# Stick-breaking attention: the score matmuls and the value matmuls of two heads issued in turn

## The chip, the cores and the metric

The kernel runs on one core of a Trainium2 chip. The metric is the device time of one execution in microseconds (us); the time given for a kernel is the median of its runs. Engines are called by the names of the profile: PE is TensorE's matrix multiplication, PEld its weight loads, ACT is ScalarE, DVE is VectorE, POOL is GpSimd, SP is SyncE.

## What is computed

The program runs a whole transformer block (stick-breaking attention, retention, feed-forward) and a second block behind it. The change lies in the stick-breaking attention: 16 heads of 64 dimensions over 512 positions, in blocks of 128.

```python
z = jnp.einsum('bhtd,bhsd->bhts', qb, kb).astype(jnp.float32) * scale
mask = s_pos[None, :] < t_pos[:, None]
log_1m_beta = jnp.where(mask, jax.nn.log_sigmoid(-z), 0.0)
after = lax.cumsum(log_1m_beta, axis=3, reverse=True) - log_1m_beta
log_a = jax.nn.log_sigmoid(z) + after
a = jnp.where(mask, jnp.exp(log_a), 0.0)
outs.append(jnp.einsum('bhts,bhsd->bhtd', a.astype(v.dtype), vb))
```

## The kernel before

The 16 heads are worked through as eight pairs. A pair's two heads share the 128 partitions: head 0's 64 dimensions lie in partitions 0 to 63, head 1's in 64 to 127. Scores and probabilities of a head are held as the four causal strips of a 512 x 512 triangle, `TRI_W` = 512, 384, 256 and 128 columns wide, 1280 columns in all, at the offsets `TRI_AT`; `TRI_ORDER` takes them as 0, 1, 3, 2.

Each engine has one program, written out by hand in order; engines meet only by semaphores. A `Count` such as `own["prob_ready"]` keeps how far an engine has counted, and `.next(n)` waits until the semaphore has gone n further. The first and the last pair are written out, the six between run in a loop of three turns with two pairs each.

What TensorE does in a pair, in order (`pair` in the tensor block, line 1731):

- Scores (L1742). For each strip three matmuls, since q and k are split into a high and a low part: hi x hi, hi x lo, lo x hi. Contraction is over 64 rows, so a head's matmuls use one row half of the array. Head 0 writes `zp[0]`, which is `aux` banks 0 to 2, head 1 writes `zp[1]`, banks 3 to 5. Each head ends with a `z_ready`. Before a head's first score matmul, TensorE waits for that head's `prob_ready` of the pair before, since ScalarE reads the probabilities out of the same PSUM region.
- Values of the pair before (`values`, L1712): for each head four fp32 matmuls with 64 weight columns. Head 0 writes partitions 0 to 63 of an `acc` bank, head 1 partitions 64 to 127 of the same bank, so each uses a column half of the array.
- A weight tile (`tile`, L1598 to L1600, 24 matmuls of 512 columns): the q projection of the next pair.
- `log_a(0)` (L1721, L1724, L1726): adds the cumulative sums onto `zp[0]` by matmuls with triangles of -1. It waits for `sp_split`, which VectorE gives with `sp_lo[0]`.
- A second tile, the k projection of the next pair.
- `log_a(1)`, the same for head 1; it waits for `sp_lo[1]`.

In the last pair a tile of the gate stands in place of the first one and none in place of the second. Behind it follow the last pair's values.

What ScalarE does in a pair (its helper `f`, so all rows have L495): abs and exp of head 0's scores into `sp[0]` (after `z_ready`), ln, then abs and exp of head 1, `osb_hi` (evicts the values), `sp_hi[0]`, ln of head 1, `sp_hi[1]`, a split of a weight unit and `qt_hi`, `prob[0]` (exp, after log_a(0)), a split and `kt_hi`, `prob[1]` (exp, after log_a(1)). VectorE adds `max(z, 0)` (L1037), masks (L1044) and subtracts `sp_hi` to give `sp_lo` (L1048). DMA and GpSimd feed the weight ring and are not touched.

Of the kernel before, what the change touches and what calls it, by code (L numbers as in the profile page):

```python
# [44 lines left out]
NB = T // P  # L45
# [5 lines left out]
SB_DIM = 64  # L51
# [25 lines left out]
TRI_AT = (0, 512, 1024, 896)  # L77
TRI_W = tuple(T - P * j for j in range(NB))
TRI = sum(TRI_W)
TRI_ORDER = (0, 1, 3, 2)  # L80
# [119 lines left out]
def build_program(nc, dram):  # L200
    ctx = ExitStack()
    with ctx:
# [3 lines left out]
        def put(name, shape, dt=F32, where=None):  # L206

            size = int(np.prod(shape[1:])) * (2 if dt == BF16 else 4)
            size = (size + 31) // 32 * 32
            offset = at[0] if where is None else where  # L210
            if where is None:
                at[0] += size
            return nc.alloc_sbuf_tensor_at(name, list(shape), dt, offset=offset), offset + size
# [33 lines left out]
        def overlay(start, *specs):  # L247

            out, o = [], start
            for name, shape, dt in specs:  # L250
# [11 lines left out]
        qt_hi, qt_lo, kt_hi, kt_lo = [put(n, (P, T), F32R, where=o)[0]  # L262
                                      for n, o in zip(("qt_hi", "qt_lo", "kt_hi", "kt_lo"), qk_at)]
# [61 lines left out]
        def bank(t):  # L325
            b = t.slot(2)
            return acc[:, b * T:(b + 1) * T]

        def sem(name):
            return ctx.enter_context(nc.semaphore(name))  # L330
# [4 lines left out]
        S = {n: sem(n) for n in (  # L335

            "dve_step", "act_step", "pool_step",
            "decay_free", "decay_loaded", "consts_loaded", "x_loaded", "tables_loaded", "consts_ready", "stored",
            "ada0_loaded0", "ada0_loaded1", "ada0_loaded2", "ada0_loaded3", "ada1_loaded", "ada_used",
            "ada_ready", "c_ready_act",  # L340
            "sq_ready", "stat_ready", "root_ready", "recip_ready", "rs_ready", "res_ready", "rsq_ready", "rsq_used",
            "hs_ready", "hrecip_ready", "glogit_ready", "tap_ready", "tap_used", "normed", "norm_hi", "x_ready",
            "v_ready", "z_ready", "log_ready", "sp_ready", "sp_hi_ready", "sp_split",
# [1238 lines left out]
        def _(pe):  # L1582
            own = {n: Count(pe, S[n]) for n in S}
# [4 lines left out]
            def wait_bank(t):  # L1588

                if t.i is not None or t.c >= 2:  # L1590
                    pe.wait_ge(acc_free[t.slot(2)], t.div(2).val())
# [34 lines left out]
            def tile(u, t, hi, lo, width=T, extra=0):  # L1626

                wait_bank(t)
                wh, wl = weights(u)
                for k in range(KT):  # L1630
                    if extra and k == KT - 1:

                        weights(u + extra)
                    m = three(bank(t)[:, 0:width], wt(wh, k), wt(wl, k), hi[:, k, :], lo[:, k, :], k == 0, k == KT - 1)
                m.then_inc(unit_used, 1 + extra)
# [68 lines left out]
            def values(t):  # L1704

                wait_bank(t)
                own["vp_ready"].next()
                for h in range(2):
                    r = slice(h * SB_DIM, (h + 1) * SB_DIM)
                    for j in range(NB):  # L1710
                        a, w = TRI_AT[j], TRI_W[j]
                        m = M(bank(t)[r, j * P:T], vp[:, j, r], prob[h][:, a:a + w], start=j == 0, stop=j == NB - 1)  # L1712
                m.then_inc(S["tile_done"], 1)

            def log_a(h):

                own["sp_split"].next()
                for j in TRI_ORDER:
                    a, w = TRI_AT[j], TRI_W[j]
                    for part in (sp_hi[h], sp_lo[h]):  # L1720
                        M(zp[h][:, a:a + w], negtri_r[:], part[:, a:a + w], start=False, stop=False, skip_group_check=True)  # L1721
                        for l in range(j + 1, NB):
                            b, v = TRI_AT[l], TRI_W[l]
                            M(zp[h][:, a + w - v:a + w], negone_r[:], part[:, b:b + v],  # L1724
                              start=False, stop=False, skip_group_check=True)
                    m = M(zp[h][:, a:a + P], ident_b[:], mask_b[:], start=False, stop=True, skip_group_check=True)  # L1726
                m.then_inc(S["log_a_ready"], 1)
# [2 lines left out]

            def pair(u, t, first, last):
                own["qk_ready"].next(2)
                for h in range(2):
                    if not first:

                        own["prob_ready"].next()
                    r = slice(h * SB_DIM, (h + 1) * SB_DIM)
                    for j in TRI_ORDER:
                        a, w = TRI_AT[j], TRI_W[j]

                        for n, (k, q) in enumerate(((kt_hi, qt_hi), (kt_hi, qt_lo), (kt_lo, qt_hi))):
                            m = M(zp[h][:, a:a + w], k[r, j * P:(j + 1) * P], q[r, j * P:T], start=n == 0 and j != 3,  # L1742
                                  stop=n == 2, skip_group_check=True)
                    m.then_inc(S["z_ready"], 1)
                if not first:
                    values(t)
                    t = t + 1
                if last:

                    tile(gate0, t, x_hi, x_lo)  # L1750
                else:
                    tile(u, t, x_hi, x_lo)
                log_a(0)
                if not last:
                    tile(u + 1, t + 1, x_hi, x_lo)
                log_a(1)

            pair(At(10), At(2), True, False)
            with loop(pe, 3, [(own["qk_ready"], 4), (own["vp_ready"], 2), (own["prob_ready"], 4),
                              (own["sp_split"], 4)]) as i:  # L1760
                for s in range(2):
                    pair(At(U0["sb_qk"] + 4 + 2 * s, i, 4), At(4 + 3 * s, i, 6), False, False)
            pair(None, At(22), False, True)
            own["prob_ready"].next(2)
            values(At(24))

            tile(gate0 + 1, At(25), x_hi, x_lo)
# [11 lines left out]
            with loop(pe, RET_H, [(own["qk_rot"], 2), (own["rv_ready"], 4), (own["rsc_ready"], 1), (own["sq_ready"], 1), (own["recip_ready"], 1),  # L1779
# [8 lines left out]
                for j in TRI_ORDER:  # L1788
                    a, w = TRI_AT[j], TRI_W[j]
                    for k in range(RET_QT):  # L1790
                        m = M(aux[:, a:a + w], rk[:, k, j * P:(j + 1) * P], rq[:, k, j * P:T],
                              start=k == 0 and j != 3, stop=k == RET_QT - 1, skip_group_check=True)
# [3 lines left out]
                for e in range(RET_VT):  # L1796
                    t = t0 + 6 + e
                    wait_bank(t)
                    for j in range(NB):
                        a, w = TRI_AT[j], TRI_W[j]  # L1800
                        m = M(bank(t)[:, j * P:T], rv[:, j, e * P:(e + 1) * P], rsc[:, a:a + w],  # L1801
                              start=j == 0, stop=j == NB - 1)
# [104 lines left out]
            for c in range(NB):  # L1907
                m = nc.tensor.transpose(aux[:, 4 * T + c * P:4 * T + (c + 1) * P], gb[:, c * P:(c + 1) * P], ident)
# [57 lines left out]
            for c in range(NB):  # L1966
# [3 lines left out]
                for src, bk in ((vf, b), (kf, 2 + b)):  # L1970
                    for h in range(GDN_H):
                        m = nc.tensor.transpose(aux[:, bk * T + h * P:bk * T + (h + 1) * P],
                                                src[:, h, c * P:(c + 1) * P], ident)
# [49 lines left out]
            for c in range(NB):  # L2023
                vn, before = solve[:, 2 + c % 2, :], state[(c + 1) % 2]

                for h in range(GDN_H):
                    hh = slice(h * P, (h + 1) * P)
                    m = M(aux[:, T + h * P:T + (h + 1) * P], xt[:, c, hh], vb[:, c * T + h * P:c * T + (h + 1) * P],
                          start=h == 0, stop=c == 0, skip_group_check=True)
                if c:  # L2030
                    own["nwt_ready"].next()
                    own["s_ready"].next()
                    for h in range(GDN_H):
                        hh = slice(h * P, (h + 1) * P)
                        m = M(aux[:, T + h * P:T + (h + 1) * P], solve[:, c % 2, hh], before[:, hh], start=False, stop=True,
                              skip_group_check=True)
# [11 lines left out]
                for h in range(GDN_H):  # L2048
                    hh, out = slice(h * P, (h + 1) * P), aux[:, 3 * T + h * P:3 * T + (h + 1) * P]
                    m = M(out, vn[:, hh], att[c % 2][:, hh], start=True, stop=c == 0)  # L2050
                    if c:
                        m = M(out, before[:, hh], egr[:, h, c * P:(c + 1) * P], start=False, stop=True)
# [9 lines left out]
            for k in range(CFM_T):  # L2062
                m = M(rs, ones, cfy[:, k, :], start=k == 0, stop=k == CFM_T - 1)
# [220 lines left out]
```

## Time and profile before

| | |
|---|---|
| median of 3 runs (2405.4 to 2406.29) | 2405.63 us |
| span of the profiled execution | 2403.4 us |
| TensorE busy | 2154.4 us, 90% |
| weight loads busy | 1750.0 us, 73% |
| VectorE busy | 1154.8 us, 48% |
| ScalarE busy | 881.3 us, 37% |
| chain that ended last, by engine | PE 66%, DVE 24%, ACT 3%, issue 3% |
| L1712 (values) in that chain | 1% |

The profile shows one execution with its instructions on each engine. Its span goes from the first to the last instruction; the device time of a run has some 2 us around it. Busy time of TensorE is an upper view, since its matmuls are pipelined and overlap in the records; so the steps are measured from start to start. A number in brackets behind a timeline row is the idle time of the engine before it, and what ended it.

### The profile page before, as it was taken

What the parts mean: (1) busy time and instruction counts of PE and PEld (TensorE: products, weight loads), DVE (VectorE), ACT (ScalarE), POOL (GpSimd) and SP (SyncE); (2) the same over time, 40 slices, a digit from 0 to 9 for tenths busy, and PEclk for the clock granted to TensorE, in tenths of its full rate; (3) what the DMA queues carried; (4) which work ended last, traced back from release to release, by engine and by line L of the source; (5) the groups of instructions that cost most, each with busy time, mean ns of one, the idle gap of its engine ahead of it and who ended that gap; (6) DMA issues with size and microseconds to landing.
All of it is one profiled execution on the core that took longest, in us unless ns stands there. A gap on an engine that the chain in (4) does not pass through costs nothing.

```text
span 2403.4 us, 28555 instructions
## 1 busy us (share of the span) xinstructions
PE 2154.4 (90%) x10018; PEld 1750.0 (73%) x10018; DVE 1154.8 (48%) x1216; ACT 881.3 (37%) x1027; POOL 949.1 (39%) x426
## 2 busy tenths in 40 slices
PE   3999998999999998999998899667979878888997
PEld 3778877787877877888886677656768556666785
DVE  6054402354454555111113743897671478787613
ACT  3466632323232334444223444543342333333321
POOL 3321133243433343444444433664275134334441
PEclk9999999999999998999999999898899999999998
DMA  7211032342424222322231221000233012222331
GB/s 250 88 38 50 9 123 102 117 150 99 157 83 148 70 91 70 102 96 96 97 105 61 79 79 62 1 1 1 97 99 129 22 49 84 74 87 71 101 108 44
DMA packets 56225, 203.58 MB, mean 85 GB/s; under 512 B 6240, under 2 KB 6368, under 8 KB 55904
## 3 DMA queue, kind: packets, MB, share of 16 engines
q1 hardware_dynamic: 56160, 202.70, 25.0%
q8 instruction: 43, 0.70, 0.1%
q14 instruction: 22, 0.18, 0.0%
HBM read 200.57 MB, written 2.10 MB: 84 GB/s over the span
## 4 chain that ended last, share of the span: by engine, by line
PE 66%; DVE 24%; ACT 3%; issue 3%; DMA 1%; POOL 1%; DVEq 1%; SPq 0%; ACTq 0%; POOLq 0%
PE acc L1598 16%; PE acc L1600 16%; PE acc L1599 16%; DVE tn L1558 5%; DVE cfy L1344 2%; PE aux L1598 2%; PE aux L1599 2%; PE aux L1600 2%; DVE tn L1293 2%; DVE tn L1556 2%; PE acc L1801 1%; PE aux L1655 1%; DVE fin L958 1%; DMA ada<-in_ada 1%; PE acc L1712 1%
## 5 line engine op out<-in xcount | busy, mean ns | idle before, releaser
L449 POOL TENSOR_TENSOR w_lo<-raw,w_hi 128x1024 fp32r<-128x1024 f32 x324 | 801.4, 2480 | 1299.3 <-ACT w_hi L495 1298.5
L1598 PE MATMUL acc<-x_hi,w_hi 128*128 128x512 f32 x1544 | 621.6, 403 | 68.5 <-DVEq L946 52.7
L1600 PE MATMUL acc<-x_hi,w_lo 128*128 128x512 f32 x1544 | 608.5, 394 | 0.0
L1599 PE MATMUL acc<-x_lo,w_hi 128*128 128x512 f32 x1544 | 608.4, 394 | 0.0
L495 ACT ACTIVATE w_hi<-raw 128x1024 fp32r<-128x1024 f32 x324 | 339.8, 1059 | 608.7 <-PE acc L1600 489.0
L1598 PEld LDWEIGHTS acc<-x_hi,w_hi 128*128 128x128 f32 x1544 | 294.5, 191 | 159.2 <-issue 78.5
L1600 PEld LDWEIGHTS acc<-x_hi,w_lo 128*128 128x128 f32 x1544 | 293.9, 190 | 63.3
L1599 PEld LDWEIGHTS acc<-x_lo,w_hi 128*128 128x128 f32 x1544 | 294.8, 191 | 58.2
L495 ACT ACT_TABLE_LOAD x91 | 116.8, 1283 | 53.0 <-PE aux L1655 22.7
L1558 DVE SCALAR_TENSOR_TENSOR tn<-fin,cols,tn 128x512 f32<-128x512 f32 x88 | 128.3, 1458 | 13.1 <-DVE tn L1558 3.3
L473 POOL TENSOR_TENSOR cfy<-cfy,tn 128x512 f32<-128x512 f32 x70 | 99.5, 1421 | 72.3 <-ACT tn L495 68.9
L1205 DVE TENSOR_TENSOR ht<-acc,tn 128x512 f32<-128x512 f32 x22 | 15.2, 691 | 182.5 <-PE acc L1600 178.7
L976 DVE SCALAR_TENSOR_TENSOR adac<-ada,c_act,adac 128x1024 f32<-128x1024 f32 x42 | 61.9, 1474 | 68.7 <-DMA ada<-in_ada 67.4
L1598 PE MATMUL aux<-w_hi,x_hi 128*128 128x512 f32 x192 | 76.2, 397 | 6.5 <-DVE x_lo L1004 5.2
L1599 PE MATMUL aux<-w_lo,x_hi 128*128 128x512 f32 x192 | 75.9, 395 | 0.0
L1600 PE MATMUL aux<-w_hi,x_lo 128*128 128x512 f32 x192 | 75.7, 394 | 0.0
L1598 PE MATMUL acc<-g_hi,w_hi 128*128 128x512 f32 x176 | 69.8, 396 | 0.2 <-DVEq L946 0.2
L1599 PE MATMUL acc<-g_lo,w_hi 128*128 128x512 f32 x176 | 69.7, 396 | 0.0
L1599 PE MATMUL acc<-h_lo,w_hi 128*128 128x512 f32 x176 | 69.7, 396 | 0.0
L1598 PE MATMUL acc<-h_hi,w_hi 128*128 128x512 f32 x176 | 69.7, 396 | 0.0
L1600 PE MATMUL acc<-g_hi,w_lo 128*128 128x512 f32 x176 | 69.7, 396 | 0.0
L1600 PE MATMUL acc<-h_hi,w_lo 128*128 128x512 f32 x176 | 69.7, 396 | 0.0
(320 smaller groups left out, 3335.7 us busy)
## 6 DMA issues: line engine op xcount, KB each, us to landing
raw<-in_weights SPq DMA_DIRECT2D x324, 512.0 KB, 3.5
ada<-in_ada SPq DMA_DIRECT2D x48, 512.0 KB, 3.7
resid<-in_x SPq DMA_DIRECT2D x1, 2048.0 KB, 12.5
out<-resid SPq DMA_DIRECT2D x8, 256.0 KB, 2.0
decay<-in_tables SPq DMA_DIRECT2D x4, 256.0 KB, 3.5
memf<-in_mem SPq DMA_DIRECT2D x1, 1024.0 KB, 4.8
angles<-in_tables SPq DMA_DIRECT2D x1, 512.0 KB, 3.6
small<-in_small SPq DMA_DIRECT2D x1, 320.0 KB, 3.1
```

Of the source, the lines that this page charges most:

```text
L449: nc.gpsimd.tensor_tensor(w_lo[s][:], raw[s][:], w_hi[s][:].bitcast(F32), ALU.subtract).then_inc(lo_ready, 1)
L473: tap_used.own(nc.gpsimd.tensor_tensor(cfy[:, n, :], cfy[:, n, :], tn[:, tap_used.at.c % 2, :], ALU.add))
L495: return nc.scalar.activation(out, in_, func, **kw)
L958: (end or step).own(V.tensor_tensor(dst, bank(t), rs_sb, ALU.mult))
L976: return V.scalar_tensor_tensor(dst[:], w, c, dst[:], ALU.mult, ALU.add)
L1293: ins = V.scalar_tensor_tensor(y, x, w, y, ALU.mult, ALU.add)
L1344: step.own(V.scalar_tensor_tensor(y, x, w, y, ALU.mult, ALU.add))
L1556: ins = V.tensor_scalar(y, x, w, b, ALU.mult, ALU.add)
L1558: ins = V.scalar_tensor_tensor(y, x, w, y, ALU.mult, ALU.add)
L1598: M(out, a_hi, b_hi, start=first, stop=False)
L1599: M(out, a_hi, b_lo, start=False, stop=False)
L1600: return M(out, a_lo, b_hi, start=False, stop=last)
```

## The change

The heads' loops move to the inside. In `pair`, one score matmul of head 0 is followed by the same one of head 1; both `prob_ready` are waited for at once ahead of the first; each head's `z_ready` is given by its last matmul, the 23rd and the 24th of the pair. In `values`, a strip of head 0 is followed by the same strip of head 1. The matmuls are the same in number and shape.

```diff
-                for h in range(2):
-                    r = slice(h * SB_DIM, (h + 1) * SB_DIM)
-                    for j in range(NB):
-                        a, w = TRI_AT[j], TRI_W[j]
+                for j in range(NB):
+                    a, w = TRI_AT[j], TRI_W[j]
+                    for h in range(2):
+                        r = slice(h * SB_DIM, (h + 1) * SB_DIM)
                         m = M(bank(t)[r, j * P:T], vp[:, j, r], prob[h][:, a:a + w], start=j == 0, stop=j == NB - 1)
...
-                for h in range(2):
-                    if not first:
-
-                        own["prob_ready"].next()
-                    r = slice(h * SB_DIM, (h + 1) * SB_DIM)
-                    for j in TRI_ORDER:
...
+                if not first:
+
+                    own["prob_ready"].next(2)
+                for j in TRI_ORDER:
...
+                        for h in range(2):
+                            r = slice(h * SB_DIM, (h + 1) * SB_DIM)
                             m = M(zp[h][:, a:a + w], k[r, j * P:(j + 1) * P], q[r, j * P:T], start=n == 0 and j != 3,
                                   stop=n == 2, skip_group_check=True)
-                    m.then_inc(S["z_ready"], 1)
+                            if j == TRI_ORDER[-1] and n == 2:
+                                m.then_inc(S["z_ready"], 1)
```

TensorE's order before, from the start of a pair in the loop through the border of the two heads (`prob_ready` is ScalarE's exp of a head, `qk_ready` the split q and k; the shape counts output partitions by columns):

```order
L119 REGISTER_ALU [waits qk_ready]
L1742 MATMUL aux<-qt_hi_84,kt_hi_86 128x512 [waits prob_ready]
L1742 MATMUL aux<-qt_lo_85,kt_hi_86 128x512
...
L1742 MATMUL aux<-qt_lo_85,kt_hi_86 128x256
L1742 MATMUL aux<-qt_hi_84,kt_lo_87 128x256
L119 REGISTER_ALU
L1742 MATMUL aux<-qt_hi_84,kt_hi_86 128x512 [waits prob_ready]
L1742 MATMUL aux<-qt_lo_85,kt_hi_86 128x512
```

The same place in the changed kernel (x2 stands for head 0's matmul and head 1's behind it):

```order
L119 REGISTER_ALU [waits qk_ready]
L1742 MATMUL aux<-qt_hi_84,kt_hi_86 128x512 [waits prob_ready]
L1742 MATMUL aux<-qt_hi_84,kt_hi_86 128x512
L1742 MATMUL aux<-qt_lo_85,kt_hi_86 128x512 x2
L1742 MATMUL aux<-qt_hi_84,kt_lo_87 128x512 x2
L1742 MATMUL aux<-qt_hi_84,kt_hi_86 128x384 x2
```

The second wait, which stood between the heads, is now part of the first one, and the two heads' matmuls alternate.

TensorE's order before at the values, between the scores and the weight tile (`prob0` and `prob1` are the heads' probabilities, `spare` holds the values of v):

```order
L1712 MATMUL acc<-prob0_94,spare_78 64x512 [waits vp_ready]
L1712 MATMUL acc<-prob0_94,spare_78 64x384
L1712 MATMUL acc<-prob0_94,spare_78 64x256
L1712 MATMUL acc<-prob0_94,spare_78 64x128
L1712 MATMUL acc<-prob1_98,spare_78 64x512
L1712 MATMUL acc<-prob1_98,spare_78 64x384
```

The same place in the changed kernel:

```order
L1712 MATMUL acc<-prob0_94,spare_78 64x512 [waits vp_ready]
L1712 MATMUL acc<-prob1_98,spare_78 64x512
L1712 MATMUL acc<-prob0_94,spare_78 64x384
L1712 MATMUL acc<-prob1_98,spare_78 64x384
L1712 MATMUL acc<-prob0_94,spare_78 64x256
L1712 MATMUL acc<-prob1_98,spare_78 64x256
```

Head 1's first strip moves from the fifth place to the second. The programs of ScalarE, VectorE, GpSimd and SyncE stay as they were.

## Rows read from the trace of the kernel before

**Rows 1.** Stretches: start:end, length, busy us per engine, PEclk, DMA.

```profile
108.00:310.00 202.00, 195.51 (x1075) 158.42 (x1074) 88.10 (x95) 131.67 (x120) 37.51 (x15) 1.00 0.10 32
```

**Rows 2.** Timeline of PE, pair 5's scores: start us, us, line, tiles, count.

```profile
207.99 0.50 PE L1742 MATMUL aux<-qt_hi,kt_hi 64*128 64x512 f32 x1
...
209.50 0.50 PE L1742 MATMUL aux<-qt_hi,kt_hi 64*128 64x512 f32 x2
...
209.90 0.56 PE L1742 MATMUL aux<-qt_hi,kt_lo 64*128 64x256 f32 x2
...
211.41 0.28 PE L1742 MATMUL aux<-qt_hi,kt_lo 64*128 64x256 f32 x1
```

**Rows 3.** Timeline of PEld, weight loads of pair 5's values and the next tile.

```profile
211.61 0.19 PEld L1712 LDWEIGHTS acc<-prob,spare 128*64 128x64 f32 x2
212.10 0.14 PEld L1712 LDWEIGHTS acc<-prob,spare 128*64 128x64 f32 x1 [0.29 <-issue]
212.53 0.14 PEld L1712 LDWEIGHTS acc<-prob,spare 128*64 128x64 f32 x1 [0.29 <-issue]
212.85 0.14 PEld L1712 LDWEIGHTS acc<-prob,spare 128*64 128x64 f32 x1 [0.19 <-issue]
213.17 0.62 PEld L1712 LDWEIGHTS acc<-prob,spare 128*64 128x64 f32 x6 [0.18 <-issue]
...
215.47 0.19 PEld L1598 LDWEIGHTS acc<-x_hi,w_hi 128*128 128x128 f32 x1 [0.17 <-issue]
```

**Rows 4.** Timelines of ACT and DVE, pair 5, in order of time.

```profile
208.16 1.24 ACT L495 ACTIVATE prob<-aux 128x1280 f32<-128x1280 f32 x1 [2.48 <-PE aux L1726]
210.27 1.24 ACT L495 ACTIVATE sp<-aux 128x1280 f32<-128x1280 f32 x1 [0.87 <-PE aux L1742]
211.54 2.57 ACT L495 ACTIVATE sp<-sp 128x1280 f32<-128x1280 f32 x2
...
217.52 1.27 ACT L495 ACTIVATE sp_hi<-sp 128x1280 fp32r<-128x1280 f32 x1
218.83 1.49 DVE L1048 TENSOR_TENSOR sp_lo<-sp,sp_hi 128x1280 fp32r<-128x1280 f32 x1 [0.42 <-ACT sp_hi L495]
```

**Rows 5.** Timeline of PE, log_a(0) of pair 5 and pair 6's first score.

```profile
221.06 0.39 PE L1721 MATMUL aux<-sp_hi,negtri_r 128*128 128x512 f32 x1
...
232.73 0.50 PE L1742 MATMUL aux<-qt_hi,kt_hi 64*128 64x512 f32 x1
```

**Rows 6.** Timeline of PE, waits of pair 1 and pair 8.

```profile
122.00 0.50 PE L1721 MATMUL aux<-sp_hi,negtri_r 128*128 128x512 f32 x1 [2.31 <-DVE sp_lo L1048]
...
299.77 0.51 PE L1721 MATMUL aux<-sp_hi,negtri_r 128*128 128x512 f32 x1 [1.30 <-DVE sp_lo L1048]
...
304.43 3.93 PE L1712 MATMUL acc<-prob,spare 128*64 128x512 f32 x16 [1.39 <-ACT prob L495]
```

**Rows 7.** Stretches of later stages, columns as in rows 1 (PEclk third from last).

```profile
1506.50:1513.30 6.80, 4.04 (x18) 3.64 (x19) 6.11 (x6) 3.85 (x7) 4.65 (x4) 0.50 0.00 0
1557.70:1619.10 61.40, 39.85 (x332) 37.72 (x330) 59.03 (x55) 28.67 (x42) 38.77 (x29) 1.00 0.00 1
1619.10:1622.50 3.40, 2.87 (x13) 2.90 (x14) 3.29 (x4) 0.69 (x2) 1.51 (x1) 0.50 0.00 0
1643.00:1646.40 3.40, 2.91 (x14) 2.94 (x15) 3.26 (x5) 0.60 (x1) 0.74 (x1) 0.50 0.00 0
```

**Rows 8.** Waits of PE from 1560 to 1616: us, times, longest.

```profile
PE aux L1980 <- DVE solve L1386: 13.2, 8, 1.8
```

**Rows 9.** Timeline of PE, single waits of later stages.

```profile
1506.67 0.68 PE L1953 MATMUL acc<-small,xt 128*128 128x128 f32 x2 [2.38 <-DVE xt L1359]
...
1619.63 0.77 PE L1980 MATMUL aux<-xm,solve 128*128 128x128 f32 x2 [2.66 <-DVE solve L1386]
...
1643.49 0.55 PE L2035 MATMUL aux<-gb,solve 128*128 128x128 f32 x1 [2.93 <-DVE gb L1427]
```

More of the change, by code:

```diff
@@ L1732, in pair @@
                 own["qk_ready"].next(2)
-                for h in range(2):
-                    if not first:
-                        own["prob_ready"].next()
-                    r = slice(h * SB_DIM, (h + 1) * SB_DIM)
-                    for j in TRI_ORDER:
-                        a, w = TRI_AT[j], TRI_W[j]
-                        for n, (k, q) in enumerate(((kt_hi, qt_hi), (kt_hi, qt_lo), (kt_lo, qt_hi))):
+                if not first:
+                    own["prob_ready"].next(2)
+                for j in TRI_ORDER:
+                    a, w = TRI_AT[j], TRI_W[j]
+                    for n, (k, q) in enumerate(((kt_hi, qt_hi), (kt_hi, qt_lo), (kt_lo, qt_hi))):
+                        for h in range(2):
+                            r = slice(h * SB_DIM, (h + 1) * SB_DIM)
                             m = M(zp[h][:, a:a + w], k[r, j * P:(j + 1) * P], q[r, j * P:T], start=n == 0 and j != 3,
                                   stop=n == 2, skip_group_check=True)
-                    m.then_inc(S["z_ready"], 1)
+                            if j == TRI_ORDER[-1] and n == 2:
+                                m.then_inc(S["z_ready"], 1)
                 if not first:
```

## Prediction

> **What bounds the kernel now.** I looked first at the busy shares over the stretch from 108 to 310 us, where all changed lines lie: TensorE is busy 195.5 of 202 us at a granted clock of 1.00, that is 2.4 GHz [rows 1]. So before the change this stage is bound by TensorE, and the next question is what stands right behind it. For that I read one pair of heads, the fifth, on each engine in turn. The times are those of the one profiled execution (span 2403.4 us); the median is 2405.6, so 2.2 us lie around the span, and differences worked out in the trace carry over to the median as they are.
>
> In the TensorE timeline of pair 5 [rows 2] the scores start at 207.99, and head 1's at 209.50. The values start at 211.61, the weight tile at 215.47 [rows 3], log_a(0) at 221.06, and the next pair's scores at 232.73 [rows 5]. A pair thus takes 232.73 - 207.99 = 24.74 us without idle time.
>
> The chain on the other engines runs beside it [rows 4]. ScalarE makes prob[1] from 208.16 to 209.40. It starts on the first scores at 210.27, does that head's abs, exp and ln, then head 1's abs and exp, evicts the values and makes sp_hi[0]; VectorE ends sp_lo[0] at 218.83 + 1.49 = 220.32. TensorE needs sp_lo[0] at 221.06. The slack is 0.74 us in a pair of 24.74, and this small number decides the case.
>
> **Part 1: one wait for both prob.** Before, head 0's scores run while ScalarE still makes prob[1] out of the PSUM region that head 1's scores will overwrite; only head 1 waits for it. Now the first score matmul waits for both. prob[1] ends at 209.40, and TensorE starts 0.05 us after such an end (in pair 8 the values start at 304.43 [rows 6], 0.05 behind the exp). So the scores start at 209.45 in place of 207.99: 1.46 us later in pairs 2 to 8, with all of TensorE's queue behind them. Pair 1 has no such wait.
>
> **Part 2: scores in turn.** Alone, a head's twelve matmuls take 1.91 us from the first start to the last: 207.99 to 209.90 for head 0, 209.50 to 211.41 for head 1 [rows 2]. From 209.50 on both heads run at once, head 0's last three beside head 1's first ones, and neither is slower than alone. Row halves therefore do run side by side. Bounds for all 24 in turn: 1.91 us (full overlap, as in that stretch) to 3.42 us (209.50 + 1.91 - 207.99, as now). I take 1.97, since the rows are of just such an overlap. The values then follow 2.17 us after the first score instead of 3.62: 1.45 less of TensorE. But head 0's scores are not ready sooner. Its last matmul was the twelfth and is now the 23rd, about 0.06 us later after the start.
>
> **Part 3: values in turn.** Before, they hold TensorE from 211.61 to 215.47, 3.86 us [rows 3]. Each value matmul runs as two passes, so the pair's eight are 16 instructions (the count in pair 8's row [rows 6]), each with a weight load. Five of head 0's eight loads are out before 213.17; then six loads follow within 0.62 us, head 0's last three and head 1's first three, and from there to the tile it is 2.30 us. That is one head's time alone, with head 0's rest hidden in it. Bounds 2.30 and 3.86; I take 2.35, so 1.5 less per pair.
>
> **The sum at full clock.** From the start of the scores to sp_lo[0] it is 220.32 - 207.99 = 12.33 us, plus 0.06, plus 0.05 to TensorE: 12.44. TensorE's own work up to log_a(0), which was 13.07 (221.06 - 207.99), shrinks to 13.07 - 1.45 - 1.5 = 10.1. So it arrives 2.3 us early and waits; some 2.2 us of that show as idle, since a matmul's tail runs into it. From log_a(0) to the end of log_a(1) nothing changes: 232.73 - 221.06 = 11.67, plus 0.1 for a weight load that the wait keeps from running ahead. Then comes the wait of 1.46. A pair takes 12.44 + 11.77 + 1.46 = 25.67, which is 0.93 more than 24.74. What the heads in turn save is spent waiting for sp_lo[0]; what the common wait costs, less the slack, is lengthened.
>
> - Pair 1: its log_a(0) waits for sp_lo already (2.31 us [rows 6]), so +0.06, and +1.46 at its end.
> - Pairs 2 to 7: 6 x 0.93 = 5.6.
> - Pair 8: log_a(1) waits for sp_lo and the values for prob (1.30 and 1.39 us [rows 6]), so the chain alone counts: +0.06. Its values, the last, are bare work: -1.5.
>
> Together 1.52 + 5.6 - 1.44 = 5.7, so **+6 us**, from +4.5 (a chain 0.2 shorter in each pair) to +7.
>
> **Part 4: the clock in the new waits.** Waits of 2.2 us are long for this trace. Where TensorE waits 1.8 us again and again, between 1560 and 1616 [rows 8], the clock stays at 1.00 [rows 7]. After waits of 2.66 and 2.93 us [rows 9] the granted clock is 0.50, the 1.2 GHz level, for the 3.4 us that follow [rows 7]; after a wait of 2.38 us [rows 9] it is 0.50 for 6.8 us, with TensorE idle in part of them [rows 7]. One wait of 2.31 us, that of pair 1 [rows 6], passed without (the stage's clock is 1.00 [rows 1]). So the new waits lie between the two sorts, nearer to those that cost. A low stretch of 3.4 us does 1.7 us of work: up to 1.7 us lost, and log_a(0) and the tile behind it are on the path. I take 1.6 for each.
>
> - Pair 1: its scores end 1.45 earlier while sp_lo comes when it did, so the wait is 2.31 + 1.45 = 3.8. That falls for sure: 1.4 to 3.0, I take 2.0.
> - Pairs 2 to 7: between none and six falls, 0 to 10. I take five: 8.0.
> - Pair 8: a fall at log_a(0) is covered by its wait at log_a(1); that wait grows to about 2.1 and may fall too: 0 to 1.7, I take 1.2.
>
> Together +11. Forecast: 2405.6 + 6 + 11 = **2422.5 us**.
>
> **Rivals.**
>
> *B: the clock holds in pairs 2 to 8.* For it: 2.31 us passed once, and 1.8 always. Against it: three of the four waits of 2.3 to 3 us quoted above fell. Then only pair 1 pays: 2405.6 + 6 + 2 = 2413.6. It also comes about if TensorE starts its matmuls strictly in the order of the program: head 0's second pass would hold head 1's first one back by a pass of 0.43 us (212.10 to 212.53 [rows 3]), the values would take 2.8, the waits would shrink to the 1.8 us that held, and the last values would save 0.4 less: 2414. Against this, head 1's loads start in the rows while head 0's last ones are still to come [rows 3]; of the 0.25 that I give to this rival, 0.05 is for it. The Trainium skill (TensorE: Matmul & The Clock Gate, Part 3, "The mechanism") states this order as a rule, strict first in, first out for matmuls; this case's rows show otherwise at 213.17.
>
> *C: no overlap when the heads alternate at every step.* For it: no row shows a switch of half at each matmul, only one change of head. Scores would take 3.42, so head 0's would be ready 1.5 us later: 8 x 1.5 = 12 on top of the 6, and the last values would save nothing, 1.5 more. The waits of pairs 2 to 8 would stay under 1.8, that of pair 1 would still reach 3.8, for 2.0: 2405.6 + 6 + 12 + 1.5 + 2 = 2427. Against it: the stretch from 209.50.
>
> *D: TensorE stays the bound, and the kernel is faster.* Per pair the order saves 1.45 + 1.5 and costs 1.46, so -1.5, and 7 x 1.5 = 10.5: 2395. This decides where sp_lo[0] comes more than 2.3 us sooner after the start of the scores; at 1 us sooner the time is as before, 2405. Against it: in ScalarE's rows one activation starts as the last ends, from 210.27 to 218.79 [rows 4]; nothing in that chain is shortened, and both heads' scores being ready together doesn't help, as ScalarE takes head 1 second.
>
> **How the numbers follow.** Forecast 0.60 at 2422.5 (its own range 2417 to 2428); B 0.25 at 2413.6; C 0.05 at 2427; D 0.10, of which half reaches faster and half stays about even. Range for 8 in 10: from 2411 (B with the low ends of the sum and of pair 1's fall) to 2428 (every wait followed by a fall, or C). A measurement of this kernel can tell about 0.2%, 4.8 us, from no change. Forecast, B and C all lie above that: slower 0.90; same 0.05; faster 0.05.
>
> **What would show it.** Right: in the TensorE timeline a wait of about 1.4 us before the scores, released by prob; 24 scores in some 2.0 us; values in some 2.3 us; a wait of about 2.2 us before log_a(0), released by sp_lo, in pairs 2 to 8, and 3.8 us in pair 1; a pair of 25.7 us at full clock and up to 27.3 with a fall; granted clock under 1.00 in the stage. Wrong: sp_lo[0] ready before TensorE has ended the tile (D), scores that still take over 3 us (C), or a clock of 1.00 from 130 to 310 us (B).

## The result, and the profile after

| | before | changed |
|---|---|---|
| median | 2405.91 us (4 runs) | 2424.02 us (4 runs, 2422.77 to 2426.15) |
| ratio | | 1.0075, 95% interval 1.0061 to 1.0088 |
| span of the profiled execution | 2403.4 us | 2420.9 us |
| attention stage | 197.94 us | 216.53 us |

The change makes the kernel 18 us slower. The last line is a measure used from here on: the time from pair 1's first score matmul to the first weight tile behind pair 8's values, in the profiled execution. It grew by 18.6 us, so the whole loss lies there. Outside this stage all kernels of this study run the same code, and their profiled executions still take from 2200.2 us to 2213.8 us there. So this stage time tells more of an edit than a median does, though it comes from one execution of each kernel.

The page of the changed kernel (busy time, and the chain that ended last by engine):

```profile
span 2420.9 us, 28552 instructions
...
PE 2151.1 (89%) x10018; PEld 1750.5 (72%) x10018; DVE 1154.6 (48%) x1216; ACT 881.4 (36%) x1027; POOL 950.1 (39%) x426
...
PE 64%; DVE 24%; ACT 6%; issue 3%; POOL 1%; DVEq 1%; DMA 1%; ACTq 0%; SPq 0%; POOLq 0%
```

ScalarE's share of the chain doubled, from 3% to 6%, and TensorE's fell from 66% to 64%.

The timeline of TensorE in pair 5 answers to [rows 2] and [rows 5]. The last number of a row is the idle time before it:

```profile
215.22 0.23 PE L1726 MATMUL aux<-mask_b,ident_b 128*128 128x128 bf16 x1
216.93 0.50 PE L1742 MATMUL aux<-qt_hi,kt_hi 64*128 64x512 f32 x2 [1.48 <-ACT prob L495]
...
218.81 0.32 PE L1742 MATMUL aux<-qt_hi,kt_lo 64*128 64x256 f32 x2
...
229.30 0.50 PE L1721 MATMUL aux<-sp_hi,negtri_r 128*128 128x512 f32 x1 [2.19 <-DVE sp_lo L1048]
...
244.07 0.50 PE L1742 MATMUL aux<-qt_hi,kt_hi 64*128 64x512 f32 x2 [1.39 <-ACT prob L495]
```

The heads do run side by side: each row of scores holds two matmuls, and all 24 start within 218.81 - 216.93 = 1.88 us plus a few hundredths inside the last row. But the pair from 216.93 to 244.07 takes 27.14 us instead of 24.74. There are two waits that weren't there: 1.48 us for prob and 2.19 us for sp_lo.

Weight loads of pair 5's values, which answer to [rows 3]:

```profile
219.06 0.20 PEld L1712 LDWEIGHTS acc<-prob,spare 128*64 128x64 f32 x4
219.54 0.14 PEld L1712 LDWEIGHTS acc<-prob,spare 128*64 128x64 f32 x2 [0.29 <-issue]
...
220.62 0.57 PEld L1712 LDWEIGHTS acc<-prob,spare 128*64 128x64 f32 x6 [0.18 <-issue]
221.37 0.19 PEld L1598 LDWEIGHTS acc<-x_hi,w_hi 128*128 128x128 f32 x1 [0.17 <-issue]
```

Loads now come two by two, one for each column half, and the values take 221.37 - 219.06 = 2.31 us, where it was 3.86.

Timelines of ScalarE and VectorE in the same pair, which answer to [rows 4]:

```profile
215.55 1.24 ACT L495 ACTIVATE prob<-aux 128x1280 f32<-128x1280 f32 x1 [2.48 <-PE aux L1726]
219.19 1.24 ACT L495 ACTIVATE sp<-aux 128x1280 f32<-128x1280 f32 x1 [2.40 <-PE aux L1742]
...
226.45 1.27 ACT L495 ACTIVATE sp_hi<-sp 128x1280 fp32r<-128x1280 f32 x1
...
227.75 1.49 DVE L1048 TENSOR_TENSOR sp_lo<-sp,sp_hi 128x1280 fp32r<-128x1280 f32 x1 [0.42 <-ACT sp_hi L495]
```

ScalarE used to be idle for 0.87 us between prob[1] and the first scores; now it is 2.40. Everything behind that is as long as before: 227.75 + 1.49 - 219.19 = 10.05 us to the end of sp_lo[0], to the hundredth.

Stretches of the changed kernel, with the columns of [rows 1] (the third number from the end is PEclk):

```profile
107.41:323.94 216.53, 184.84 (x1064) 152.81 (x1064) 86.73 (x93) 130.43 (x118) 37.14 (x15) 0.93 0.09 28
161.60:165.00 3.40, 3.40 (x26) 3.07 (x24) 0.00 (x0) 0.26 (x1) 0.00 (x0) 0.50 0.00 0
226.90:229.80 2.90, 0.70 (x3) 0.46 (x3) 2.45 (x3) 2.09 (x2) 0.00 (x0) 1.00 0.00 0
229.80:233.20 3.40, 3.40 (x16) 3.30 (x16) 1.87 (x4) 1.39 (x2) 0.00 (x0) 0.50 0.00 0
```

Over the stage the granted clock is 0.93, where it was 1.00 [rows 1]. In pair 5 TensorE idles up to 229.30, and from 229.80 to 233.20 it has the 1.2 GHz level. Such a fall follows the wait at log_a(0) in all eight pairs, and one more stands in pair 3's scores, at 161.60, behind a wait for prob.

Waits of TensorE from 100 to 325 us (us in total, times, longest):

```profile
PE aux L1721 <- DVE sp_lo L1048: 19.5, 9, 3.8
PE aux L1742 <- ACT prob L495: 10.1, 7, 1.5
...
PE acc L1598 <- ACTq L616: 0.8, 1, 0.8
```

The last one is new too. The gate's tile behind pair 8's values waits for its bank, which ScalarE frees; before, the longer values hid that.

### The profile page after: what moved, and what is told of

It reads as the page before. It is cut to its first block, busy times and chain, and to the rows that moved or that the text cites. A ratio compares the mean times of both kernels' runs of the same rounds, so it can differ in the third digit from the quotient of the medians.

```text
span 2420.9 us, 28552 instructions
## 1 busy us (share of the span) xinstructions
PE 2151.1 (89%) x10018; PEld 1750.5 (72%) x10018; DVE 1154.6 (48%) x1216; ACT 881.4 (36%) x1027; POOL 950.1 (39%) x426
## 4 chain that ended last, share of the span: by engine, by line
PE 64%; DVE 24%; ACT 6%; issue 3%; POOL 1%; DVEq 1%; DMA 1%; ACTq 0%; SPq 0%; POOLq 0%
PE acc L1598 16%; PE acc L1599 16%; PE acc L1600 16%; DVE tn L1558 5%; DVE cfy L1344 2%; ACT sp L495 2%; PE aux L1598 2%; PE aux L1599 2%; PE aux L1600 2%; DVE tn L1293 2%; DVE tn L1556 2%; PE acc L1802 1%; PE aux L1655 1%; PE aux L1721 1%; DVE fin L958 1%
```

## Experiments

Theory W is that of the prediction. The common wait for prob puts 1.46 us into the chain of a pair; what alternating the matmuls saves ends in a wait for sp_lo; and the waits of more than 2 us let the clock fall. The rivals have letters in the expectations. Every kernel was timed against the kernel before on the same chip. The diffs are shortened to the lines that matter, and some calls in them are abridged.

| kernel | median us | ratio, 95% interval | stage us | stretches of low clock in the stage |
|---|---|---|---|---|
| before | | 1 | 197.9 | 0 |
| changed | 2424.0 | 1.0075 (1.0061 to 1.0088) | 216.5 | 9 |
| values in turn only | 2404.8 | 0.9991 (0.9979 to 1.0003) | 195.9 | 2 |
| scores in turn only | 2413.1 | 1.0041 (1.0027 to 1.0054) | 206.4 | 1 |
| common wait only | 2438.5 | 1.0147 (1.0130 to 1.0165) | 230.5 | 6 |
| changed, waits at log_a(0) filled | 2412.5 | 1.0036 (1.0022 to 1.0050) | 205.4 | 1 |
| changed, eviction later | 2414.5 | 1.0034 (1.0021 to 1.0047) | 206.7 | 3 |
| values in turn, eviction later | 2402.3 | 0.9984 (0.9976 to 0.9993) | 191.8 | 2 |
| before, eviction later | 2409.8 | 1.0017 (1.0005 to 1.0028) | 198.7 | 1 |
| common wait, wait filled | 2420.1 | 1.0054 (1.0036 to 1.0073) | 208.7 | 1 |

### Values in turn only

```diff
 def values(t):
-    for h in range(2):
-        for j in range(NB):
+    for j in range(NB):
+        for h in range(2):
```

> Only the values alternate; the scores and their two waits are as before. Theory W (the common wait for prob lengthens the chain, and the long waits of TensorE drop its clock): values shrink from 3.86 to 2.35 us, TensorE comes to log_a(0) after 11.6 us instead of 13.07 and waits about 0.7 us for sp_lo, no fall of the clock in the stage; a pair takes 24.2 instead of 24.74, the last values save 0.8 net: 2405.9 - 6 x 0.56 - 0.8 = 2401.8. Rival H (matmuls on half of the array in turn are what lets the clock fall): falls in most pairs here too, 2410 or more. Rival C (no overlap at single steps): values still 3.9 us, 2405.9.

The attention stage of this kernel as one stretch, with its clock:

```profile
110.27:306.12 195.85, 186.71 (x1065) 153.81 (x1065) 86.75 (x93) 130.51 (x118) 37.17 (x15) 0.97 0.09 31
```

TensorE's waits for sp_lo in it (us in total, times, longest):

```profile
PE aux L1721 <- DVE sp_lo L1048: 7.0, 8, 2.1
```

Pairs 2 to 7 take 24.17 us on average, as expected (24.2). TensorE waits 0.71 to 0.75 us before each of their log_a(0), and the clock holds there. So the values in turn don't drop the clock by themselves. The stage gains 2.1 us instead of 4.1, since the clock fell twice at the ends: in pair 1's scores, behind its 1.50 us wait for kt_lo, and in pair 8's wait. Over the whole kernel it can't be told from no change.

### Scores in turn only

```diff
 def pair(u, t, first, last):
+    if not first:
+        own["prob_ready"].next(2)
-    for h in range(2):
-        if not first:
-            own["prob_ready"].next()
-        for j in TRI_ORDER:
-            for n, (k, q) in enumerate(...):
+    for j in TRI_ORDER:
+        for n, (k, q) in enumerate(...):
+            for h in range(2):
```

> Only the scores alternate, with the common wait for both prob; the values are as before. Theory W: the chain is as long as in the changed kernel (0.93 us more in each of pairs 2 to 7, 1.5 in pair 1), but TensorE comes to log_a(0) after 11.6 us and waits only about 0.7 us, so the clock falls in pair 1 alone (wait 3.8 us): 2405.9 + 7.2 + 1.7 = 2414.8. Rival H (alternating halves drop the clock): falls in most pairs, about as the changed kernel, 2424.

The stage as one stretch:

```profile
109.24:315.67 206.43, 184.74 (x1065) 146.74 (x1065) 86.77 (x93) 130.45 (x118) 37.54 (x15) 0.99 0.09 29
```

TensorE's timeline at pair 5's log_a(0):

```profile
225.06 0.50 PE L1721 MATMUL aux<-sp_hi,negtri_r 128*128 128x512 f32 x1 [0.63 <-DVE sp_lo L1048]
```

The median is 2413.1 us, near the 2414.8 of theory W. Pairs 2 to 7 take 25.56 to 25.75 us (25.67 was worked out), the wait is 0.63 us, and the clock falls in pair 1 alone. After this run and the one before, rival H is out for the scores and for the values. This kernel has the changed kernel's chain with slower values. Those slower values fill the wait, and it is 11 us faster (by the stage 10).

### The common wait alone

```diff
 def pair(u, t, first, last):
+    if not first:
+        own["prob_ready"].next(2)
     for h in range(2):
-        if not first:
-            own["prob_ready"].next()
```

> Only the wait: both prob are waited for ahead of the scores, whose order and that of the values stay as before. Theory W: 1.46 us of idle TensorE in front of the scores of pairs 2 to 8 and nothing to pay for it, log_a(0) without a wait, a pair takes 26.2 us, no fall of the clock: 2405.9 + 7 x 1.46 = 2416.1. Rival K (the common wait is hidden, and the clock is the whole loss): 2406.

The median is 2438.5 us, 22 us more than expected by theory W and the largest miss of the study. Two stretches of low clock in this kernel, in the scores and values of pairs 6 and 7:

```profile
250.30:260.60 10.30, 10.30 (x34) 7.06 (x33) 2.34 (x3) 6.29 (x5) 0.00 (x0) 0.50 0.00 0
281.10:291.30 10.20, 10.20 (x31) 7.10 (x33) 2.34 (x3) 6.28 (x5) 0.00 (x0) 0.50 0.00 0
```

Its waits of TensorE for prob:

```profile
PE aux L1742 <- ACT prob L495: 10.1, 7, 1.5
```

The wait for prob is the same as in the kernel with the scores in turn (10.1 us in seven waits). There the clock held behind all seven. Here, with one head after the other, it fell in five of them (pairs 2, 4, 5, 6 and 7) and stayed low for 6.8 to 10.2 us, through scores and values. Pair 3, the one of pairs 2 to 7 without a fall, takes 26.2 us, as worked out; the others take 29.4 to 31.0. So the size of the wait itself was right, rival K is out, and what TensorE runs behind a wait seems to matter too. The profiled execution is the fastest of this kernel's four: it took 2432.6 us at a mean clock of 0.958, the other three 2436.9 to 2444.3 at 0.952 to 0.955. The last experiment returns to this.

### The changed kernel with its waits filled

```diff
 def tile(u, t, hi, lo, width=T, extra=0, fill=0):
     wait_bank(t)
     wh, wl = weights(u)
+    for _ in range(fill):
+        M(bank(t), wt(wh, 0), hi[:, 0, :], start=True, stop=True)
...
-        tile(u, t, x_hi, x_lo)
+        tile(u, t, x_hi, x_lo, fill=12 if first else 6)
...
-        tile(gate0, t, x_hi, x_lo)
+        tile(gate0, t, x_hi, x_lo, fill=6)
```

> The changed kernel with more work: ahead of the first weight tile of a pair TensorE runs 6 matmuls of 512 columns (12 in pair 1) into the bank that the tile then starts anew; their results are not used. They take 1.4 us (2.7 us) out of the waits before log_a(0). Theory W: waits of 0.8 us in place of 2.2, sp_lo as early as in the changed kernel, no fall of the clock but perhaps one in pair 8: 2405.9 + 6 + 0 to 1.7 = 2412 to 2413.5, so 11 us faster than the changed kernel with 54 matmuls more. Rival H (the alternating halves drop the clock): the falls stay, 2424 or more. Rival L (the waits alone, at any clock, are the loss): 2424.

The stage of the filled kernel:

```profile
107.15:312.58 205.43, 184.59 (x1118) 150.56 (x1118) 86.76 (x93) 130.49 (x118) 37.18 (x15) 0.99 0.09 29
```

Its waits at log_a, which is L1723 in this kernel:

```profile
PE aux L1723 <- DVE sp_lo L1048: 8.6, 9, 2.1
```

The count of matmuls is 1118 in place of 1064, 54 more, and the kernel is 11.6 us faster than the changed one by the medians (2412.5 against 2424.0); by the two ratios of the table it is 9, and the stage is 11.1 us shorter. The waits of pairs 2 to 7 went from 2.2 to under 0.9 us, and no fall follows them. A pair takes 25.57 to 25.74 us instead of 27.3. So rivals H and L are out. This settles the second half of the loss: it is the clock, and it comes from the waits before log_a(0). One fall is left, in pair 8's scores.

### The eviction moved later

```diff
 # ScalarE
 exp(1)
+high(0)
 if not first:
     own["osb_hi_ready"].own(...)
-high(0)
 # VectorE
 keep(0)
+low(0)
 if not first:
     out_lo(t, p - 1)
-low(0)
```

On the changed kernel:

> The changed kernel with ScalarE's eviction of the values (osb_hi) moved behind sp_hi[0], and VectorE's half of it behind sp_lo[0]. That takes 0.8 us out of the chain from the scores to sp_lo[0]. Theory W: the waits before log_a(0) shrink from 2.2 to 1.4 us in pairs 2 to 7, a pair takes 24.9 us, the clock falls in pair 1 (wait 3.8 us) and perhaps in pair 8: 2405.9 + 1 + 1.7 to 3.5 = 2409 to 2411. If the falls came from something else than these waits they stay: 2405.9 + 1 + 11 = 2418.

The stage of this kernel:

```profile
110.41:317.09 206.68, 178.09 (x1065) 144.83 (x1065) 86.67 (x93) 130.10 (x118) 37.44 (x15) 0.95 0.08 28
```

Its waits of TensorE for sp_lo:

```profile
PE aux L1721 <- DVE sp_lo L1048: 17.1, 9, 3.8
```

Pairs 2, 3, 4, 6 and 7 take 24.86 to 24.99 us, as expected, with waits of 1.5 us and no fall behind them. From ScalarE's first activation to the end of sp_lo[0] pair 5 takes 9.33 us, 0.72 less than before. The median of 2414.5 is 3.5 to 5.5 us over the expectation. The clock fell in pair 5's scores too, and in pair 8, whose log_a(1) now waits 2.97 us: sp_lo[0] comes sooner, but sp_lo[1] comes some 0.3 us later.

With the values in turn and the scores as before:

> Only the values alternate, and the eviction is moved behind sp_hi[0] and sp_lo[0]; scores and their waits as in the kernel before. Theory W: with 0.8 us less in the chain sp_lo[0] is there when TensorE comes, so the 1.5 us of the values are gained in full: pairs 2 to 7 take 23.3 in place of 24.74, 2406 - 8.8 - 0.8 = 2396.5. If the values in turn are worth nothing for another reason: 2405, as with the values alone.

The stage of this kernel:

```profile
107.30:299.14 191.84, 186.69 (x1064) 153.80 (x1065) 86.67 (x93) 130.12 (x118) 37.09 (x15) 0.97 0.09 31
```

The one wait for sp_lo that is left, in pair 8:

```profile
PE aux L1721 <- DVE sp_lo L1048: 3.0, 1, 3.0
```

In pairs 2 to 7 TensorE no longer waits for sp_lo at all, and a pair takes 23.44 us (23.3 expected): the 1.3 us of the values arrive. The stage is 6.1 us shorter than before. This version is the fastest of the study, 0.9984 of the kernel before with an interval below 1, and 22 us ahead of the changed one. Its median lies 5.8 us over the 2396.5 that were expected. Some 2.5 of this are the two ends of the stage, where the clock fell, and 0.8 the pairs that took 23.44 us; the rest lies outside the stage.

On the kernel before, alone:

> The kernel before with the eviction moved alone. Theory W: TensorE is the bound there and has 0.7 us of slack to sp_lo[0]; more slack changes nothing: 2406. If the chain already sets the pace in part, up to 0.7 us for each of six pairs less: 2402.

The stage of this kernel:

```profile
110.22:308.96 198.74, 195.75 (x1064) 159.03 (x1064) 86.71 (x93) 130.47 (x118) 37.52 (x15) 0.98 0.09 30
```

Pairs 2 to 7 take 24.72 to 24.74 us, nothing less. More slack behind an engine that is busy throughout is worth nothing; only together with the shorter values does it pay. The stage is 0.8 us longer, with a fall in pair 1. The rest of the 4 us in the median is not explained by this stage, whose profiled execution took 2403.7 us.

### The common wait alone, filled

```diff
 if not first:
+    wait_bank(t)
+    for _ in range(6):
+        M(bank(t), negtri_r[:], x_hi[:, 0, :], start=True, stop=True)
     own["prob_ready"].next(2)
 for h in range(2):
```

> The kernel with the common wait alone, and the 1.46 us ahead of the scores filled with 6 matmuls of 512 columns on the whole array, whose results are not used. That kernel took 2438 where 2416 was expected, and its clock fell in the scores of pairs 2, 4, 5, 6 and 7. Theory F (idle wait followed by the scores of one head after the other, which use half of the array, lets the clock fall): no falls in pairs 2 to 7, 2416. Rival G (the scores one head after the other alone do it, whatever lies ahead): the falls stay, 2436 or more.

The stage of this kernel, with six matmuls more for each of seven waits:

```profile
109.76:318.44 208.68, 205.99 (x1107) 165.84 (x1107) 86.70 (x93) 130.46 (x118) 37.50 (x15) 0.98 0.08 28
```

There is no fall in pairs 2 to 8, and pairs 2 to 7 take 26.18 or 26.19 us each. So rival G falls: the scores one after the other do no harm where TensorE was busy just ahead, and theory F fits. Beyond the one profiled execution, the clock of this kernel's six runs is 0.962 to 0.967, above every run of the common wait alone. The stage is 10.7 us longer than before; 7 x 1.46 = 10.2 were expected. The one low stretch, 6.8 us, is in pair 1 behind its own wait of 1.5 us. The median has some 4 us more than the stage explains.

## Why the prediction came out, point by point

- *One wait for both prob.* 1.46 us in each of pairs 2 to 8 was expected; TensorE's seven waits are 1.39 to 1.48 us. The kernel with this wait alone, filled, gives its price without a fall of the clock: 26.18 us for a pair against 24.74.
- *Scores in turn.* 1.97 us was taken, 1.9 measured; rival C is out. The more telling number is another one. Head 1's scores can't start before prob[1], and in the kernel before they started 0.1 us behind it and overlapped head 0's last ones by themselves. Its last score started 211.41 - 209.40 = 2.01 us behind prob[1]; in the changed kernel the last two start from 218.81 on, 2.02 us behind its end at 215.55 + 1.24 = 216.79. TensorE thus gains nothing there, and head 0's scores, which feed the chain, come 1.5 us later: ScalarE's wait for them behind prob[1] went from 0.87 to 2.40 us.
- *Values in turn.* 2.35 taken, 2.31 measured. The step that missed here is "Its values, the last, are bare work: -1.5": half of that, 0.76 us, went into the wait of the gate's tile for its bank. The strict order of matmuls, which rival B takes in, would have made the values 2.8 us. The prediction reads from weight loads [rows 3] that the order isn't strict, and the starts of the matmuls bear it out: before, head 1's first one, of 512 columns, starts at 213.175 us, ahead of head 0's at 213.385, 213.600 and 213.710, which stand earlier in the program.
- *The sum at full clock,* +6. The filled version of the changed kernel has no falls in pairs 2 to 7, and a stage 7.5 us longer with one fall in pair 8. Its pairs take 25.57 to 25.74 us where 25.67 was worked out.
- *The clock,* +11. The changed kernel's stage is 11.1 us longer than the filled version's. By parts that is 1.55 us in pair 1 (2.0 taken) and 10.8 in pairs 2 to 7 (8.0 taken). In pair 8 it is 1.2 us shorter (1.2 longer taken), since the filled version has a fall there that costs time and the changed kernel's costs none. "I take five" was too few: all six pairs from 2 to 7 fell at log_a(0), so rival B is out. Pair 8's fall there was covered by its wait at log_a(1), which shrank to 0.57 us and brought no second one. And one fall came where the working had none: in pair 3's scores, behind a wait of 1.48 us, which made that pair 28.48 us long instead of 27.3. The prediction treated waits of 1.8 us and less as safe from the rows of one other stage. The common wait alone shows how far that is from a rule: five falls behind seven waits of 1.4 us.
- *Rival D* is out: the chain from ScalarE's first activation to the end of sp_lo[0] stayed at 10.05 us. (It isn't as tight as the prediction has it: ScalarE idles 0.20 us ahead of osb_hi, before and after alike.)

The total was close in part by luck, because the misses of the clock's terms were small and of both signs: one fall more in pairs 2 to 7, one in pair 3's scores and 0.8 us at the end, against pair 1's cheaper fall and pair 8's, which cost nothing. In the profiled executions the stages outside the attention make up -1.1 us.

## What to carry to other kernels

Putting two half-array matmuls side by side shortens TensorE's work only where both have their inputs at the same time; look first whether the hardware already overlaps them at the border, and which of the two the next engine is waiting for. A saving on a busy engine turns into a wait as soon as the chain behind it has less slack than the saving, so shorten that chain in the same edit (here by 0.7 us, by moving an eviction), or expect no more than the slack: of the 1.5 us of the values a pair gained 0.57 without that, and 1.30 with it. And count an idle wait of TensorE at more than its length: ahead of work on the path it can also cost half of the low stretch that follows. Here unused matmuls in the wait made two kernels faster, the changed one and the common wait alone.

## What the runs showed that was not expected

- Waits of TensorE of 1.4 us were followed by the low clock when the scores behind them ran one head at a time (five of seven, in the common wait alone), and by none of seven when the two heads ran side by side in the kernel with the scores in turn. Filled with whole-array matmuls, the same place had none of seven. The granted clock depends on more than the length of the wait. In the four kernels with the heads' scores in turn three such falls did come, in pairs 3, 5 and 8; what decides it stays open.
- The same instructions can fall in one execution and hold in another, so the counts above, each from one execution, are not fixed. Up to pair 1's scores, TensorE's program is the same in the six kernels with one head after the other, and so is the wait of 1.50 us ahead of them. The clock fell in those scores in four of the six, and held in the kernel before and in the common wait alone. At pair 1's log_a(0) the 2.31 us of the kernel before passed at 1.00 [rows 6]. The common wait alone has the same wait there, and the low clock behind it (a timeline row, and a stretch with the columns of [rows 1]):

```profile
119.20 0.50 PE L1721 MATMUL aux<-sp_hi,negtri_r 128*128 128x512 f32 x1 [2.32 <-DVE sp_lo L1048]
...
120.60:124.00 3.40, 3.40 (x19) 3.40 (x18) 1.86 (x4) 2.29 (x3) 0.00 (x0) 0.50 0.02 5
```

- Two matmuls on different row halves start practically together (within 0.06 us in the changed kernel's pair 5), and a head's twelve take the same time beside the other's as alone: 1.91 us before for one head, 1.9 us after for both.
- The low stretches differed in length. All nine of the changed kernel lasted 3.4 us; the five in the scores of the common wait alone lasted 6.8 to 10.2, and so did two of the changed kernel with the eviction later, at its waits of 3.79 us in pair 1 and 2.97 us in pair 8.
